# Two raw pairs in place of three, and five high/low slots in place of four, in the weight stream of a hybrid decoder layer

### What is the reference?

```python
ada = c @ w_ada + b_ada                       # shift, scale, gate
h = layer_norm(x) * (1 + scale) + shift
fq, fk, fv, flog, sq, sk, sv, g_fox, g_swa, m_fox, m_swa = split(h @ w_in)
o_fox = forgetting_attention(fq, fk, fv, flog, b_f)          # 8 heads of 128, causal
o_swa = sliding_window_attention(sq, sk, sv, attn_sinks)     # 16 heads of 64, window 128
y_fox = (o_fox * silu(g_fox)) @ w_br_fox
y_swa = (o_swa * silu(g_swa)) @ w_br_swa
merged = sigmoid(m_fox) * y_fox + sigmoid(m_swa) * y_swa
x = layer_norm(ALPHA * x + gate * (merged @ w_out)) * ln_g + ln_b
```

### What was edited?

`RAW_SLOTS` goes from 3 to 2 and `SLOTS` from 4 to 5; `MORE_SLOTS` goes from 5 to 4, so that the number of high/low slots after `TAIL` stays 9, and `AHEAD` becomes 4. `w_raw` shrinks by 4 KB per partition and `w_hi` and `w_lo` grow by 2 KB each. In the opening the third `load_start` is no longer issued at the start, but by the loop behind it, once its slot is free.

```diff
-SLOTS, MORE_SLOTS = 4, 5
+SLOTS, MORE_SLOTS = 5, 4
 AHEAD, FAR_AHEAD = SLOTS - 1, SLOTS + MORE_SLOTS - 1
 OPEN_COLS = 3 * P
 OPEN_PAIRS = KD // 2
-RAW_SLOTS, TAIL_SLOTS, END_SLOTS = 3, 4, 6
+RAW_SLOTS, TAIL_SLOTS, END_SLOTS = 2, 4, 6
...
                 load_start(0)
                 load_start(1)
                 load_ada(1)
-                load_start(2)
                 load_ada(2)
                 load_ada(3)
```

### Where does the old version spend its time?

How to read it: one execution, slowest core, us unless ns; L and a number is a source line. 1 busy time by engine, 2 the same in 40 slices (tenths; PEclk the granted TensorE clock), 3 DMA queues, 4 the chain that set the end, 5 groups by cost and what they waited for, 6 DMA issues and landing times.

```text
span 911.7 us, 14269 instructions; the slowest of 8 cores (899.8 to 911.7 us)
## 1 busy us (share of the span) xinstructions
PE 850.3 (93%) x4332; PEld 661.7 (73%) x4332; DVE 548.4 (60%) x845; ACT 429.3 (47%) x722; POOL 9.3 (1%) x29
## 2 busy tenths in 40 slices
PE   4989999988999999999999999999999999988993
PEld 1566666656778887777788777778877788767783
DVE  3556655366553346676567556665566455667895
ACT  3532222243553345545445545455545455475671
POOL 1000000100000000000000000000000000000000
PEclk9899999989999999999999999999999999997786
DMA  7999965334445346766666666857776556999881
GB/s 246 334 334 336 325 227 188 117 113 164 139 142 171 104 151 198 238 200 207 197 219 222 189 204 219 244 180 214 211 220 204 153 179 228 320 323 333 271 271 46
DMA packets 52201, 195.57 MB, mean 215 GB/s; under 512 B 6160, under 2 KB 8856, under 8 KB 49824
## 3 DMA queue, kind: packets, MB, share of 16 engines
q1 hardware_dynamic: 44096, 181.52, 62.3%
q10 hardware_dynamic: 8032, 13.15, 4.4%
HBM read 188.88 MB, written 5.77 MB: 213 GB/s over the span
## 4 chain that ended last, share of the span: by engine, by line
PE 75%; DMA 8%; DVE 6%; issue 4%; ACT 4%; SPq 1%; ACTq 1%; DVEq 0%
PE units L1288 33%; PE own_bank L1277 7%; PE own_bank L1279 6%; PE own_bank L1278 6%; DMA w_raw<-w_main 4%; PE turn_bank L1302 3%; DVE w_lo L921 3%; DMA x_raw<-x_turned 3%; ACT w_hi L622 2%; PE units L1277 2%; PE units L1279 2%; PE units L1278 2%; PE score_banks L1272 1%; DMA ada_ring<-w_ada_tiles 1%; PE own_bank L1288 1%
## 5 line engine op out<-in xcount | busy, mean ns | idle before, releaser
L921 DVE TENSOR_TENSOR w_lo<-w_raw,w_hi 128x512 fp32r<-128x512 f32 x341 | 226.4, 689 | 187.1 <-ACT w_hi L622 185.3
L622 ACT CAST w_hi<-w_raw 128x512 fp32r<-128x512 f32 x341 | 202.3, 620 | 219.4 <-PE units L1288 102.9
L1288 PE MATMUL units<-h_hi,w_hi 128*128 128x512 f32 x480 | 156.1, 406 | 5.0 <-DVE w_lo L921 3.2
L1288 PE MATMUL units<-h_hi,w_lo 128*128 128x512 f32 x480 | 152.0, 398 | 0.0
L1288 PE MATMUL units<-h_lo,w_hi 128*128 128x512 f32 x480 | 151.8, 397 | 0.0
L1277 PE MATMUL own_bank<-w_hi,h_hi 128*128 128x512 f32 (+1 forms) x288 | 115.4, 401 | 16.1 <-DVE w_lo L921 14.8
L1279 PE MATMUL own_bank<-w_hi,h_lo 128*128 128x512 f32 (+1 forms) x288 | 110.8, 385 | 0.0
L1278 PE MATMUL own_bank<-w_lo,h_hi 128*128 128x512 f32 (+1 forms) x288 | 110.6, 384 | 0.0
L1288 PEld LDWEIGHTS units<-h_hi,w_lo 128*128 128x128 f32 x480 | 90.8, 189 | 22.2
L1288 PEld LDWEIGHTS units<-h_lo,w_hi 128*128 128x128 f32 x480 | 90.7, 189 | 22.1
L1288 PEld LDWEIGHTS units<-h_hi,w_hi 128*128 128x128 f32 x480 | 87.5, 191 | 24.3 <-issue 6.6
(11 more groups left out here) (286 smaller groups left out, 1137.1 us busy)
## 6 DMA issues: line engine op xcount, KB each, us to landing
w_raw<-w_main SPq DMA_DIRECT2D x211, 512.0 KB, 4.6
late_f<-w_main SPq DMA_DIRECT2D x47, 512.0 KB, 12.1
ada_ring<-w_ada_tiles SPq DMA_DIRECT2D x11, 2048.0 KB, 17.9
ada_more<-w_ada_tiles SPq DMA_DIRECT2D x5, 2048.0 KB, 20.1
x_raw<-x_turned SPq DMA_DIRECT2D x8, 1024.0 KB, 15.9
staged<-staging ACTq DMA_DIRECT2D x18, 256.0 KB, 2.4
w_raw<-w_start SPq DMA_DIRECT2D x8, 384.0 KB, 20.2
swa_raw<-staged ACTq DMA_DIRECT2D x16, 128.0 KB, 6.2
```

What stands on the lines that cost most here:

```text
L622: nc.scalar.copy(slot_hi[w_slot(w)], raw).then_inc(S["piece_hi"], 1)
L921: tt(slot_lo[w_slot(w)], raw, slot_hi[w_slot(w)].bitcast(F32), ALU.subtract).then_inc(S["piece_lo"], 1)
L1288: last = mm(banks[a], w, h[:, k, halves[a]], start=(k == 0 and part == 0), stop=(stop and part == 2))
```

### How long did it take before?

| | |
|---|---|
| time, median of 2 runs | 914.53 us (913.48 to 915.57) |
| profiled execution, its own time | 913.52 us |
| its span | 911.7 us on the slowest core (899.8 to 911.7) |
| TensorE busy | 850.3 us, 93% of the span |
| VectorE busy | 548.4 us, 60% |
| ScalarE busy | 429.3 us, 47% |
| moved by DMA | 195.57 MB, mean 215 GB/s |
| granted TensorE clock, by core | 0.964 to 0.984 of full speed |

### What happened to the run time?

Slower: a run takes 12.1% more time than it did.

| | before | after |
|---|---|---|
| time, median | 914.21 us (10 runs) | 1023.79 us (11 runs) |
| ratio to before | | 1.1208, 95% interval 1.1176 to 1.1239 |
| span of the profiled execution | 911.7 us | 1019.1 us |
| TensorE busy | 850.3 us, 93% | 880.0 us, 86% |
| gate stretch, mean of 8 cores | 365.4 us | 462.5 us |

The kernel is slower by 12.1%. Some executions of either kernel show a lower granted clock on one die and take longer, and the ratio leaves them out. The gate stretch is taken from the start of the first gate sum to the start of the last, on each core's own trace. It alone lost 97 us; what lies ahead of it lost 10 us, and what lies behind it nothing. (A profile shows the slowest core; the last two rows of the table are means of all eight.)

The account below looks back on a forecast made before the run. The prediction took the ring of raw slots (load, cast, subtract, reload) to bound the kernel: 914.5 us + 74 in the gate stretch - 10 outside it = 978 us, 80% between 938 and 1015 us.

Parts of the forecast that it names:

- two turns side by side in place of three: Raw-slot ring in the gate stretch: two slots give a pair every 3.15 us, stretch 74 us longer.
- The three-slot ring already runs at its limit: Gate stretch before the change: a 7.8 us turn in three slots gives a pair every 2.6 us, against 2.62 us seen.
- The load of 4.1 us: Raw-slot load with two slots: estimated at 4.1 us, between 3.3 least and 4.7 median, against 5.1 to 5.6 before.
- The strongest way to the other side: Rival: loads of 3.3 us, turn 5.5 us, stretch 18 us longer, cast ring regains 16.1 us, 916 us; within 2%: 0.11.
- The hold of 2.2 us: Raw slot, landing to next load: 2.2 us, which with the 4.1 us load makes a turn of 6.3 us.
- my 139: Gate stretch: about 139 pairs loaded in 364 us, counted from the schedule.
- the 438 us of my sum: Gate stretch after the change: 139 pairs at 3.15 us each, 438 us.
- Minus 10 us outside the stretch: Outside the gate stretch: the fifth cast slot removes part of TensorE's 16.1 us of waits, 10 us allowed.
- an average of 4.3 us between pairs: Outside the gate stretch: some 53 pairs in 231 us, one about every 4.3 us, which two slots can supply.
- 97 against 74: Gate stretch: the prediction put its lengthening at 74 us.

### Why the prediction had the direction and the cause, and was short in size

I predicted 978 us, and the kernel took 1023.8 us, above the top of the range (1015 us). Below, the gate stretch is the time from the start of the first gate sum to the start of the last: 365.4 us before and 462.5 us after, as means of the eight cores. A turn of a raw slot is a load and the hold behind it, from the landing to the next load into the same slot.

**The main cause: two turns side by side in place of three.** The prediction said that a raw slot goes through load, cast and subtraction before it can be loaded again, and that two such turns cannot feed the stretch in which gate pieces are streamed. The measurements show this. The chain in that stretch went from 38.8% on TensorE's units and 9.7% on weight loads to 6.9% and 44.7%; with the raw slots alone changed, the kernel lost as much (ratio 1.1162, 1.1076 to 1.1247, against 1.1208); and with each half of a slot loaded by itself, so that four smaller turns ran in the same memory, the kernel came back from 1023.8 to 938.1 us.

**"The three-slot ring already runs at its limit": wrong.** I had seen one chained turn of 7.8 us, a third of it 2.6 us, and a pair every 2.62 us, and taken the agreement for a limit. The load in that turn was a long one (5.58 us, where the median of the stretch was 4.6 us). With every load of the kernel before cut to half its columns, the median load in the stretch fell to 3.1 us and the stretch only from 365.4 to 358.3 us, while the mean hold grew from 3.55 to 4.65 us. TensorE was busy for 355.5 of the 364.3 us of the stretch on the slowest core, and a turn had grown until it filled the time there was. This did not spoil the sum, which compared the new turn with the measured stretch, but it was a wrong reading.

**The load of 4.1 us: about right.** The mean was 4.0 us (the median on the slowest core 3.8 us), shorter than the 4.6 us of before, as forecast for two slots. The strongest way to the other side, loads of 3.3 us that leave the time at 916 us, did not come about.

**The hold of 2.2 us: the step that failed.** I took it from one undisturbed turn and put it into every turn. The 136 loads in two slots took 462.5 us, which makes a turn 6.8 us, and the records of the single loads divide it into a mean load of 4.0 us and a mean hold of 2.8 us. Each 0.1 us in the turn is 6.8 us in the stretch (68 turns per slot), so the 0.6 us that the hold was short are 41 us; the shorter load and 136 pairs in place of my 139 gave back about 16 us of them (0.1 x 68, and 3 x 3.15). That leaves the 25 us between the 438 us of my sum and the measured 462.5 us. The undisturbed turn is indeed the usual one: on the slowest core 88 of 135 holds are at most 2.35 us. But 43 are over 2.6 us, up to 7.56 us, and they make the mean. Followed back through the trace's waits, 37 of these 43 are held up longest by other work in the in-order queues of ScalarE and VectorE (softmax steps, table loads of ScalarE, casts and subtractions for the attention), and 6 by a wait until TensorE has freed a cast slot. This is a reading of the trace. The one part of it that was taken out by a run is most of the columns of the softmax steps: without them the stretch lost 9.1 us with two raw slots and 8.0 us with three, so they are at most about a fifth of the 41 us. How the rest divides among the other work stays open.

**"Minus 10 us outside the stretch": wrong in sign.** I had compared an average of 4.3 us between pairs with the turn, and counted on the fifth cast slot. But an average does not show the bursts: ahead of the gate stretch the kernel before started its pair loads between 1.2 and 11.4 us apart. There the casts' wait for loads rose from 10.1 to 49.9 us, the loads' share of the chain from 2.2% to 20.5%, and 9.8 us were lost. TensorE's wait for low parts, from which the 10 us were to come, rose from 16.1 to 73.6 us over the span. The fifth cast slot gave nothing that the time shows (1024.5 us without it, 1023.8 us with it). So 23 us of the error stand in the stretch (97 against 74) and 20 us ahead of it (+10 against -10).

### What carries over to other kernels?

A ring of buffers gives one buffer per (load + hold) / slots, and the hold is the mean over the stage with whatever stands in the consumers' in-order queues (2.8 us here), not that of one undisturbed turn (2.2 us): count the loads, divide the stretch by them, multiply by the slots, and take off the mean load. Where the ring is not the limit this gives an upper bound, since the hold then also contains time in which nobody needed the buffer; cutting every load to half its bytes shows in one run which case it is (here 7 us of 365.4 us with three slots, 43.5 us of 462.5 us with two). When the memory for a third buffer is gone, letting each half of a buffer go back as soon as its own consumer has taken it can bring most of the time back (here 86 of 110 us).

### What did the runs show of the hardware?

A 512 KB load with 4 KB rows had a median of 3.8 us in the gate stretch of the changed kernel, and one of half the bytes 3.1 us, so half the bytes took away 18% of the time, not half. If the rest of a load grows evenly with its bytes, about 2.4 us of it do not depend on its size (an estimate: 3.1 - 0.7). With four slots of 256 KB in the same memory the median load was 3.6 us; these loads have rows of 2 KB, the half loads of 1 KB, and more of them run side by side, and no run tells the two apart. The Trainium skill's page "DMA: Bandwidth & Descriptors", section "Rules for kernel authors", advises at least 1 MiB per DMA for the most bandwidth. In the opening of the changed kernel, where most bytes come in loads of 1 and 2 MB, up to 334 GB/s were moved, which is in line with it; but near the end up to 338 GB/s were moved in loads of at most 512 KB, so no run here shows that a load must be that large. In the gate stretch, where the raw slots set the time, smaller loads were better: 256 KB loads in four turns took 938.1 us and 512 KB loads in two turns 1023.8 us with the same buffer memory, so there the measurement decides for the smaller load.

With the longer waits for weights the granted clock fell too. The changed kernel, in three stretches of 4 us:

```profile
462.00:466.00 4.00, 1.90 (x10) 1.31 (x8) 1.29 (x2) 1.14 (x2) 0.00 (x0) 0.96 0.73 259
466.00:470.00 4.00, 4.00 (x21) 4.00 (x20) 1.53 (x3) 1.01 (x2) 0.00 (x0) 0.50 0.74 207
470.00:474.00 4.00, 4.00 (x12) 3.32 (x12) 3.07 (x6) 2.17 (x4) 0.00 (x0) 0.50 0.34 79
```

TensorE was busy for only 1.90 us of the first 4 us, while a load was awaited; then it worked without a break at a granted clock of 0.50, that is 1.2 in place of 2.4 GHz, and the 24 matmuls of a unit that began at 470.75 us took 8.11 us where 5.60 us is usual. The Trainium skill's page "TensorE: Matmul & The Clock Gate", section "HAM oscillation — how this bites in real kernels", tells of waits for DMA that send TensorE back to the low clock before the next burst; the order of events in this trace agrees. Over the gate stretch the clock fell from 1.00 to 0.94, and with four small turns in the same memory it was 0.98. This is at most a part of the loss: if it is 0.50 for 12% of the 458.7 us, the higher clock would have saved at most about 27 us (an estimate, half of 55), and TensorE's units are only 6.9% of the chain there.
